# Other PSUM banks for every second group of state products, and a key factor moved from the keys to the queries

## The edit

Odd-numbered groups and group 0 of the state products keep banks 4 and 5; the even groups from 2 on use banks 2 and 3. The products of a group wait for the state updates that read the bank before, and T and SS, which use banks 2 and 3 too, wait for state updates as well. For the gates, with s = sigmoid(-f): the logarithm is of 1 - (1 - lb) s, the keys are s times the decay, and the factor (1 - lb) is multiplied into qg by VectorE; GpSimd's pass over `sig` (L1069) is gone.

```diff
--- before.py
+++ after.py
@@ -700,7 +700,29 @@
         elif what == "SS":
             self.of["SS", a, i] = bk.take((2, 3)[self.of["n", a, i] % 2])
         elif what == "U":
-            self.of["U", a, i] = [bk.take(4, 0), bk.take(5, 0)]
+            banks = (2, 3) if i >= 2 and i % 2 == 0 else (4, 5)
+            self.of["U", a, i] = [bk.take(banks[0], 0), bk.take(banks[1], 0)]
+
+
+def states_after(h, i):
+
+    return 35 * h + min(35, 4 * (i + 1))
+
+
+def states_before_bank(h, i):
+
+    if i == 0:
+        return states_after(h - 1, 7) if h else 0
+    if i == 2:
+        return 35 * h
+    return states_after(h, max(i - 2, 0))
+
+
+def states_of_last_pair(a):
+
+    if a == 0:
+        return 0
+    return states_after((a - 1) // 5, pair_groups((a - 1) % 5)[-1])
 
 
 def qg_done(pair):
@@ -779,6 +801,8 @@
             w.wait_ge(s["kg"], 2 * (a + 1))
             w.wait_ge(s["free%d" % u.bank], u.before)
             for d in range(2):
+                w.wait_ge(s["S%d" % d], states_of_last_pair(a))
+            for d in range(2):
                 for j in range(2 if p == 0 else 4):
                     mm = pe.transpose(out=pk[:, 4 * d + j, :], in_=k.kg[d][:, j * 128:(j + 1) * 128], identity=k.identB)
             mm.then_inc(s["full%d" % u.bank], 1)
@@ -794,12 +818,13 @@
                 mm.then_inc(s["full%d" % u.bank], 1)
         elif what == "U":
             ut = of["T", a]
+            last_U = a
             w.wait_ge(s["free%d" % ut.bank], ut.after)
             w.wait_ge(s["free%d" % of["v", 0, 17].bank], of["v", 0, 17].after)
             for u in of["U", a, i]:
                 w.wait_ge(s["free%d" % u.bank], u.before)
             for d in range(2):
-                w.wait_ge(s["S%d" % d], 35 * h + 4 * i)
+                w.wait_ge(s["S%d" % d], states_before_bank(h, i))
             for d in range(2):
                 c0 = block_tokens(pair_blocks(p)[d])[0] // 64
                 for n, c in enumerate(group_chunks(i, d)):
@@ -831,6 +856,8 @@
         elif what == "SS":
             u = of["SS", a, i]
             n_sq += 1
+            for d in range(2):
+                w.wait_ge(s["S%d" % d], states_of_last_pair(last_U + 1))
             w.wait_ge(s["osq"], n_sq)
             w.wait_ge(s["free%d" % u.bank], u.before)
             pe.matmul(k.bank(u.bank), lhsT=k.onesM, rhs=k.osq[of["n", a, i] % 2], start=True, stop=True).then_inc(s["full%d" % u.bank], 1)
@@ -873,7 +900,7 @@
             for d in range(2):
                 u = of["f", a, d]
                 w.wait_ge(s["full%d" % u.bank], u.full)
-                act.activation(out=k.sig[par][d][:, 0:nt], in_=k.bank(u.bank)[:, 0:nt], func=AF.Exp, scale=-1.0).then_inc(s["free%d" % u.bank], 1)
+                act.activation(out=k.sig[par][d][:, 0:nt], in_=k.bank(u.bank)[:, 0:nt], func=AF.Exp).then_inc(s["free%d" % u.bank], 1)
             for d in range(2):
                 u, sg = of["f", a, d], k.sig[par][d][:, 0:nt]
                 w.wait_ge(s["free%d" % u.bank], u.after)
@@ -887,7 +914,7 @@
                 w.wait_ge(s["lbv"], 1)
             for d in range(2):
                 w.wait_ge(s["sg"], 2 * a + d + 1)
-                act.activation(out=k.lf[par][d][:, 1:1 + nt], in_=k.sig[par][d][:, 0:nt], func=AF.Ln, scale=k.lbv[:, 1, d, h:h + 1], bias=k.lbv[:, 0, d, h:h + 1]).then_inc(s["lf"], 1)
+                act.activation(out=k.lf[par][d][:, 1:1 + nt], in_=k.sig[par][d][:, 0:nt], func=AF.Ln, scale=k.lbv[:, 2, d, h:h + 1], bias=k.oneB[:, 0:1]).then_inc(s["lf"], 1)
         elif what == "E":
             w.wait_ge(s["marg"], a + 1)
             for d in range(2):
@@ -1006,7 +1033,7 @@
                 if h >= 2:
                     uo = of["O", h - 2, b]
                     w.wait_ge(s["full%d" % uo.bank], uo.full)
-                dve.tensor_tensor(out=k.qg[h % 2][d][:, (b - 1) * 512:b * 512], in0=k.qf[:, (b - 1) * 512:b * 512], in1=k.G[d], op=ALU.mult).then_inc(s["qg"], 1)
+                dve.scalar_tensor_tensor(out=k.qg[h % 2][d][:, (b - 1) * 512:b * 512], in0=k.qf[:, (b - 1) * 512:b * 512], scalar=k.lbv[:, 1, d, h:h + 1], in1=k.G[d], op0=ALU.mult, op1=ALU.mult).then_inc(s["qg"], 1)
         elif what == "scan":
             if a == 0:
                 w.wait_ge(s["lf_zero"], 1)
@@ -1063,17 +1090,12 @@
                 G3 = k.G[d][:, 0:nt].rearrange("p (c l) -> p c l", l=64)
                 out = k.lf[par][d][:, 1:1 + nt].rearrange("p (c l) -> p c l", l=64)
                 pool.tensor_tensor(out=out, in0=G3, in1=G3[:, :, 31:32].to_broadcast([128, nch, 64]), op=ALU.subtract).then_inc(s["sub"], 1)
-            for d in range(2):
-                sg = k.sig[par][d][:, 0:nt]
-                w.wait_ge(s["lf"], 2 * a + d + 1)
-                pool.tensor_scalar(out=sg, in0=sg, scalar1=k.lbv[:, 2, d, h:h + 1], scalar2=k.lbv[:, 1, d, h:h + 1], op0=ALU.mult, op1=ALU.add).then_inc(s["kk"], 1)
         elif what == "E":
             if a >= 1:
                 for u in ([of["T", a - 1]] if (a - 1) % 5 == 0 else [of["A", a - 1, 0], of["A", a - 1, 1]]):
                     w.wait_ge(s["full%d" % u.bank], u.full)
             for d in range(2):
                 w.wait_ge(s["Em"], 2 * a + d + 1)
-                w.wait_ge(s["kk"], 2 * a + d + 1)
                 pool.tensor_tensor(out=k.kg[d][:, 0:nt], in0=k.sig[par][d][:, 0:nt], in1=k.lf[par][d][:, 1:1 + nt], op=ALU.mult).then_inc(s["kg"], 1)
         elif what == "U" and i >= 1:
             for d in range(2):
```

## The program it belongs to

```python
def hgrn_gates(f_raw, lb):
    f = lb + (1.0 - lb) * jax.nn.sigmoid(f_raw)
    return 1.0 - f, jnp.log(f)                 # key, log decay

def step(S, inp):                              # chunks of 64 tokens, both directions
    qb, kb, vb, gb = inp
    G = jnp.cumsum(gb, axis=2)
    diff = G[:, :, :, None, :] - G[:, :, None, :, :]
    decay = jnp.exp(jnp.where(mask, diff, -jnp.inf))
    A = jnp.einsum('bhtk,bhsk,bhtsk->bhts', qb, kb, decay)
    o = jnp.einsum('bhts,bhsv->bhtv', A, vb) + jnp.einsum('bhtk,bhkv->bhtv', qb * jnp.exp(G), S)
    G_last = G[:, :, -1:, :]
    S_new = jnp.exp(G_last[:, :, 0, :])[..., None] * S + jnp.einsum('bhsk,bhsv->bhkv', kb * jnp.exp(G_last - G), vb)
    return S_new, o
```

## Where the time went without the edit

| what | value |
|---|---|
| time, median of 3 runs | 1373.54 us (1373.14 to 1375.25) |
| time of the profiled execution | 1376.17 us |
| its span on the slowest core (core 3) | 1375.0 us |
| spans of the eight cores | 1368.2 to 1375.0 us |
| busy over the span | PE 78%, DVE 48%, ACT 49%, POOL 41% |
| recurrent heads, state updates (L999) | first start 695.4 us, last 992.0 us |
| busy of 40 us, from 780 to 820 us | PE 18.89, DVE 30.30, ACT 22.23, POOL 24.05 us |
| granted TensorE clock there | 0.66 |

### Its profile

How to read it: one execution, slowest core, us unless ns; L and a number is a source line. 1 busy time by engine, 2 the same in 40 slices (tenths; PEclk the granted TensorE clock), 3 DMA queues, 4 the chain that set the end, 5 groups by cost and what they waited for, 6 DMA issues and landing times.

```text
span 1375.0 us, 21512 instructions; the slowest of 8 cores (1368.2 to 1375.0 us)
## 1 busy us (share of the span) xinstructions
PE 1076.1 (78%) x7244; PEld 569.9 (41%) x7244; DVE 654.0 (48%) x1492; ACT 678.1 (49%) x975; POOL 559.8 (41%) x523
## 2 busy tenths in 40 slices
PE   1067788868999999999965648565259999699998
PEld 0013334435666666664433323232224444344443
DVE  0034555541234333331068677786835666435443
ACT  0005444427888899993566646565224444222200
POOL 1006777753323223321058666574704545313110
PEclk9988887777999999999988858787578999899999
DMA  9802111007423110003001001000764332341147
GB/s 137 178 0 77 47 46 46 16 0 116 71 41 54 32 29 2 2 2 46 1 0 25 1 1 24 1 2 1 181 157 148 96 114 87 99 85 47 62 164 264
DMA packets 26711, 86.08 MB, mean 63 GB/s; under 512 B 8661, under 2 KB 9813, under 8 KB 23528
## 3 DMA queue, kind: packets, MB, share of 16 engines
q0 software_dynamic: 3888, 29.36, 13.3%
q1 hardware_dynamic: 22714, 55.34, 13.0%
HBM read 97.26 MB, written 16.79 MB: 83 GB/s over the span
## 4 chain that ended last, share of the span: by engine, by line
PE 53%; DVE 16%; issue 12%; POOL 8%; another core or an unknown queue 5%; ACT 4%; DMA 1%; DVEq 0%; POOLq 0%; ACTq 0%; SPq 0%
PE psum L478 10%; PE psum L445 9%; PE psum L1381 8%; PE psum L1215 6%; PE psum L1390 4%; PE psum L766 4%; POOL arena L393 4%; PE psum L746 2%; PE psum L755 2%; POOL arena L1085 2%; DVE arena L1319 2%; DVE arena L999 2%; DVE arena L363 2%; PE psum L488 1%
## 5 line engine op out<-in xcount | busy, mean ns | idle before, releaser
L501 ACT ACTIVATE arena<-psum 128x1024 bf16<-128x1024 f32 x288 | 275.0, 1046 | 32.1 <-PE psum L445 22.6
L478 PEld LDWEIGHTS psum<-arena 128*128 128x128 bf16 x2304 | 154.8, 98 | 85.3 <-DVE arena L515 16.4
L478 PE MATMUL psum<-arena 128*128 128x129 bf16 x2304 | 183.5, 221 | 6.4 <-DVE arena L515 4.2
L445 PE MATMUL psum<-arena 128*128 128x512 bf16 x576 | 177.1, 390 | 4.8 <-POOL arena L564 4.5
L1381 PE MATMUL psum<-arena 128*128 128x512 bf16 x512 | 113.0, 384 | 0.0
L999 DVE SCALAR_TENSOR_TENSOR arena<-arena,psum 128x128 f32<-128x128 f32 x272 | 75.6, 340 | 52.7 <-PE psum L810 36.8
L564 POOL TENSOR_SCALAR arena<-arena 128x512 bf16<-128x512 bf16 x32 | 49.7, 1562 | 105.9 <-PE psum L445 102.2
L1215 PE MATMUL psum<-arena 128*128 128x512 bf16 x384 | 88.1, 387 | 0.0
L766 PE MATMUL psum<-arena 128*128 128x512 bf16 (+1 forms) x320 | 86.0, 436 | 1.4 <-ACTq L109 1.4
L1085 POOL TENSOR_TENSOR arena<-arena 128x512 bf16<-128x512 f32 x64 | 80.9, 1292 | 4.9 <-DVE arena L999 4.9
L378 POOL TENSOR_TENSOR arena<-arena 128x1024 bf16<-128x1024 f32 x18 | 42.4, 2353 | 98.1 <-DVE arena L342 98.1
(11 more groups left out here) (188 smaller groups left out, 1997.1 us busy)
## 6 DMA issues: line engine op xcount, KB each, us to landing
arena<-x SPq DMA_DIRECT2D x32, 512.0 KB, 4.6
out<-arena SPq DMA_DIRECT2D x32, 512.0 KB, 5.4
arena<-ada_w POOLq DMA_DIRECT2D x12, 1024.0 KB, 10.8
arena<-out SPq DMA_DIRECT2D x16, 512.0 KB, 5.8
arena<-even_w_A POOLq DMA_DIRECT2D x4, 1024.0 KB, 51.7
arena<-even_w_out SPq DMA_DIRECT2D x8, 512.0 KB, 4.7
arena<-odd_w_D POOLq DMA_DIRECT2D x4, 1024.0 KB, 13.1
arena<-odd_w_out SPq DMA_DIRECT2D x8, 512.0 KB, 3.9
```

The costliest lines, as they stand in the source:

```text
L445: mm = pe.matmul(k.bank(3 + 2 * (g % 2) + m), lhsT=k.qkT[:, 4 + b // 4, j * 128:(j + 1) * 128], rhs=k.qz[b % 2][m], start=True, stop=True)
L478: mm = pe.matmul(acc_of(k, m, t)[:, 0:129], lhsT=k.Et[g % 3][:, m * 512 + t * 128:m * 512 + (t + 1) * 128], rhs=k.vaug[:, j, b // 4, 0:129 ...
L501: e = act.activation(out=k.Et[g % 3], in_=k.psum[:, 3 + 2 * (g % 2):5 + 2 * (g % 2), :].rearrange("p b n -> p (b n)"), func=AF.Exp)
```

## Expected

No engine is full; a loop of engines, run once per pair, sets the pace. 1.9 + 2.4 less at most 1.2, about 3.1 us a head, 9.3 for three heads; the last gives back some 2: 1381 us, range 1370 to 1390.

## Measured

Change in run time: +0.59%.

| kernel | median | fast executions against those of the kernel before |
|---|---|---|
| before | 1375.25 us (5 runs) | |
| after | 1382.08 us (1380.77 to 1384.13, 5 runs) | ratio 1.0059, 95% interval 1.0041 to 1.0077 |

The change makes the kernel slower by 0.59%, which is 8.1 us of 1375, interval 5.6 to 10.6 us. The profiled execution of after took 1380.77 us, its slowest core, core 6, 1379.6 us from first to last instruction (the cores 1374.0 to 1379.6 us).

What follows compares the result with a forecast made beforehand.

Steps and rivals of the forecast that it cites:

- The last updates end after kg, so the transposes get later: Before each pair's transposes: the last two updates follow Smid, after kg; at pair 3 they end 2.4 us after transposes began.
- Pair 4, where VectorE waits for the 512-column projection: At pair 4 transposes began 2.4 us before the updates' end; the projection VectorE awaits moves too: 2.4 us a head.
- Pair 3, 1.9 us a head through the margins' exponential, less at most 1.2 for the pass: At pair 3 the margins' exponential moves about 2.4 us, updates needing it about 1.9; the removed pass offsets at most 1.2.
- The removed pass, at most 1.2 us a head: GpSimd's pass lay directly ahead of kg only in the step up to pair 4; removal saves at most 1.2 us.
- Nothing lost at pair 2: At pair 2 the new wait costs nothing, since TensorE waited until 875.03 for VectorE's output scaling anyway.
- The last head gives back some 2 us: The last head has no next head's gates to project, so it gives back some 2 us.
- The way to the other side: Slack behind projections absorbs the new wait; the removed pass shortens 16 pairs by about 1 us: 1358 us; faster: 0.16.
- the sign of the sum: Whole kernel: slower by over 0.2%, chance 0.73; within 0.2%, 0.11.

Runs made afterwards that it cites:

- banks and waits alone: The kernel after with the old gate arithmetic and GpSimd's pass back, keeping the new banks and all new waits: 1384.11 us, ratio 1.0069 against before.

## Afterwards

### Why the prediction was right, and where it was not

The main cause of the slower kernel is one wait. The key transposes write PSUM bank 2, which the second group's state products now use, so TensorE holds the transposes, and the projection of the next gates behind them, until VectorE has finished every state update of the pair before. With this wait alone added to the kernel before, it took 1387.1 us, ratio 1.0094 (1.0076 to 1.0113), 12.9 us slower. The gate arithmetic gives part of it back: alone it took 1367.4 us, 7.3 us faster. Both parts together are 8.1 us slower (5.6 to 10.6); 7.5 us net had been forecast from a kernel at 1373.5 us.

**The last updates end after kg, so the transposes get later: right.** The last two updates need GpSimd's Smid pass (the states for the output matmuls), and GpSimd makes the decayed keys, kg, first. Before, the transposes started 2.4 us ahead of the end of the updates; after, 0.14 us behind it, at pair 3 and at pair 4 alike.

**Pair 4, where VectorE waits for the 512-column projection: right, 2.4 us a head forecast, 3.0 us measured** (8.9 us in three heads on core 6). From the end of the last update to the first state products of pair 4 it was 4.0, 3.8 and 3.8 us in the three heads before, and is 7.1, 6.5 and 7.1 us after (core 6 both times). Of the 3.1, 2.7 and 3.3 us more, 2.5 us in each head is the later start of the transposes. The rest is the projection behind them, at a lower clock: it took 4.81, 4.57 and 4.58 us, and takes 5.34, 4.80 and 5.33 us. The granted clock, as a share of full speed, and the busy times on core 6 follow. Before, the projection of pair 4's step in the first head, and the one behind the sums of squares in the second:

```profile
core 6: us, PE busy (x) PEld busy (x) DVE busy (x) ACT busy (x) POOL busy (x), PEclk, DMA share, GB/s
744.85:749.66 4.81, 4.81 (x22) 1.87 (x21) 4.06 (x11) 1.17 (x2) 3.50 (x5) 0.75 0.00 0
796.10:800.80 4.70, 4.70 (x19) 1.74 (x18) 2.19 (x9) 0.60 (x1) 3.45 (x4) 0.75 0.01 3
```

After (the first two rows are the transposes' wait and the projection behind it in the first head, the last two the sums of squares and the projection in the second):

```profile
core 6: us, PE busy (x) PEld busy (x) DVE busy (x) ACT busy (x) POOL busy (x), PEclk, DMA share, GB/s
740.00:749.90 9.90, 1.84 (x26) 1.70 (x21) 8.17 (x21) 5.16 (x14) 8.04 (x7) 0.66 0.00 0
749.90:755.30 5.40, 5.40 (x21) 2.03 (x21) 2.68 (x10) 1.18 (x2) 1.87 (x4) 0.67 0.58 102
794.20:800.70 6.50, 4.72 (x20) 2.17 (x20) 5.75 (x6) 3.53 (x5) 2.25 (x2) 0.72 0.00 0
800.70:804.40 3.70, 3.70 (x22) 1.58 (x21) 2.41 (x9) 0.60 (x1) 2.08 (x2) 1.00 0.02 4
```

Ahead of the 0.67 TensorE was idle for 8.06 us without a break; ahead of the same projection before, on the same core, the second group's products had stood in the middle of the wait (pauses of 5.26 and 2.80 us), and the clock was 0.75. The length of the pause alone does not explain it: in the second head of after the pause was 8.24 us and the clock 0.75, and on core 3 of before it was 0.67 in the second head behind pauses of 4.62 and 3.14 us. What sets it stays open. The Trainium skill, in "TensorE: Matmul & The Clock Gate", Part 1, "What's actually happening", says that the array falls to its lower clock after idle time and returns to 2.4 GHz through activity. These rows agree in so far as the clock was 0.67 behind the 8.06 us pause and 1.00 behind the sums of squares; 0.67 and 0.75 lie between the levels of 1.2 and 2.4 GHz (0.50 and 1.00).

That the projection, and not the transposes, passes the delay on at pair 4 is shown by moving it ahead of them on TensorE, in both kernels (1346.96 us for after, 1345.26 us for before). The transposes of after still waited 46.5 us for the updates, but pair 4 no longer cost 8.9 us more than in the kernel before: it took 1.2 us less than in the kernel before reordered in the same way, and pair 2 of the first head 1.1 us less. The gate arithmetic gives 0.2 us at pair 4 and nothing at that pair 2, so it does not account for this. The bank change was not free in this order either: over the stage of the recurrent heads after reordered was still 3.8 us behind, at pair 2 of the later heads above all. The Trainium skill, "PSUM — Partial Sum Buffer", "Engine vs sequencer instructions", says that matmuls start and complete in program order; that is what makes a wait of the transposes a wait of the matmuls behind them. The trace agrees: at pair 4 of the second head the transposes start at 827.91 and the projection at 829.58.

**Pair 3, 1.9 us a head through the margins' exponential, less at most 1.2 for the pass: wrong.** This step had it that the updates need the exponential of the margins made in the same step. The updates of a pair use exponentials made a step earlier; in after they started at 819.64, ahead of that exponential at 820.67. What depends on ScalarE's chain is kg. It was indeed 2.0 us later counted from the last update (6.77 us to the margins' exponential, against 4.81 before), but kg had been held by GpSimd's pass for about as long: kg started 8.25 us after the last update in after and 8.30 us before. So the wait cost nothing net at pair 3 (38.7 us in three heads, before and after). It cost there what the removed pass would have given: with the gate arithmetic alone kg started after 7.20 us, and the three pairs took 35.5 us.

**The removed pass, at most 1.2 us a head: too small.** It was said to hold kg only in the step up to pair 4, with kg waiting for ScalarE elsewhere. In the trace of before, from 690 us on, kg waited for ScalarE in 11 of 19 steps on core 3 and came straight behind the pass in the other eight, two in each head. Alone the gate arithmetic shortened the stage of the recurrent heads by 5.7 us and the kernel by 7.3. The direct effect was sized well, 1.0 to 1.1 us at each pair 3; another 1.1 us came at the end of that stage and 1.2 us in the steps around pair 0; 2.1 us gained at pair 1 of the later heads went again at their pair 2.

**Nothing lost at pair 2: right for heads 2 to 4, wrong for the first head.** In heads 2 to 4 the second block's scores wait for VectorE's output scaling as before, so the transposes have time: with their wait alone these pairs took 54.1 us, against 53.8. The first head has no outputs yet, so that wait is missing and the new one costs 2.9 us once. The row this was read from belongs to the third head.

**A gain nobody had counted:** pair 2 of heads 2 to 4 became 4.1 us shorter. The sums of squares wait for state updates too, and now run shortly ahead of the projection, with short transposes and scores in between. The clock over that projection was then 1.00 and it took 3.6 us, against 4.8 us at 0.75 before: 1.2 us in each of three heads. With this wait alone added to the kernel before, 4.2 us were saved in these pairs, but 2.7 us were lost at pair 1 of the same heads, and the stage was 0.9 us shorter than before.

**The last head gives back some 2 us: right, 2.2 us.** From VectorE's last margins to its last state update it took 17.0 us, against 19.2. The gate arithmetic alone gave 1.1 us of it, and banks and waits alone 1.1.

**The way to the other side, that slack takes up the new wait and the pass is worth 1 us in each of 16 pairs: not so.** It had 1358 us for that case. Only at pair 3 was there slack, at pair 4 there was none, and the removed pass alone gave 7.3 us, not 16.

So the total came this close partly by luck, through errors of opposite sign. Counted too high was pair 3 (0.7 us a head net of the pass, against none); counted too low or not at all were pair 4 (0.6 us a head), the first head's pair 2 (2.9 us), what the pass gives outside pair 3 (2.5 us of its 5.7 us in the stage) and the gain at the output steps (4.1 us). What was foreseen is the mechanism at pair 4 and its size, the end of the last head, and the sign of the sum.

### What to carry to other kernels

Before a PSUM bank gets a second user, look at which reader comes last and what the first user's instruction has behind it on TensorE: a wait that seems to have slack on its own data delays all the matmuls after it. A piece of work that waits for nobody, here the next pair's projection, can be moved ahead of the waiting ones; this order was worth 32 us in the kernel before and some 35 in the kernel after (1382.1 to 1347.0 us), more than anything in the change itself. And take apart a change of two halves: one was worth 7.3 us, and it was hidden by the other's 9.5.

### What was not expected of the hardware

The same sixteen 128x512 matmuls took from 3.6 to 6.3 us, by what stood ahead of them and by core. Behind 3.7 us of 128x512 float32 matmuls, with short gaps of about 1 us in between, they took 3.6 us on core 6, at a granted clock of 1.00. Behind a wait of 6.5 us with only a few 128x128 matmuls around it, the clock was 0.75 on core 6 (4.8 us) and 0.57 on core 3 (6.3 us). A later start of the matmuls of the sums of squares thus shortened the step they were in.
